# Dilated attention: score matmuls read residue-ordered copies of q, and the turns are laid out with other lengths

**Profile.** The page is one execution under the profiler, slowest core; times in us unless marked ns, Lnnn a source line. Parts: engine busy times, 40 slices in busy tenths (PEclk is TensorE's granted clock), DMA queues, the critical chain, the costliest instruction groups (busy, mean ns, idle before and its releaser), DMA issues.

```text
span 2561.5 us, 47491 instructions; the slowest of 8 cores (2550.0 to 2561.5 us)
## 1 busy us (share of the span) xinstructions
PE 2324.4 (91%) x13424; PEld 956.1 (37%) x13424; DVE 1940.4 (76%) x2854; ACT 1955.5 (76%) x2721; POOL 375.5 (15%) x355
## 2 busy tenths in 40 slices
PE   5888599999757889999899879998999999999999
PEld 2444244454412333333333323333333333333444
DVE  4888475865878778987988888889878887888432
ACT  5656477677667779799889887988899889899262
POOL 3567321222500000000000000000000000000010
PEclk9989799999758999999999999999999999999999
DMA  8851223324323976356426542654365366356483
GB/s 200 199 138 50 89 88 116 103 93 105 108 85 120 171 156 128 123 128 128 113 94 126 128 95 89 126 123 121 97 120 102 120 150 118 89 115 105 142 140 83
DMA packets 142586, 302.58 MB, mean 118 GB/s; under 512 B 32640, under 2 KB 71680, under 8 KB 140288
## 3 DMA queue, kind: packets, MB, share of 16 engines
q0 software_dynamic: 34432, 104.35, 25.4%
q1 hardware_dynamic: 107904, 195.21, 23.9%
HBM read 336.73 MB, written 67.11 MB: 158 GB/s over the span
## 4 chain that ended last, share of the span: by engine, by line
PE 70%; DVE 8%; DMA 7%; issue 7%; ACT 5%; POOL 2%; DVEq 0%; POOLq 0%; SPq 0%; another core or an unknown queue 0%; ACTq 0%
PE pb L1020 20%; PE pb L1034 12%; PE pb L597 6%; PE pb L945 6%; PE pb L974 5%; PE pb L960 4%; PE pb L958 4%; PE pb L575 3%; PE pb L998 3%; PE pb L541 2%; DMA oa<-osb 2%; POOL t L399 1%; DMA W<-w_in 1%; PE pb L248 1%; PE pb L544 1%
## 5 line engine op out<-in xcount | busy, mean ns | idle before, releaser
L1020 PE MATMUL pb<-h2T,ring 128*128 128x512 bf16 x2816 | 678.7, 382 | 13.7 <-DMA ring<-wgu 8.7
L1066 ACT ACTIVATE E<-pb 128x1024 bf16<-128x1024 f32 (+1 forms) x576 | 562.1, 976 | 109.1 <-PE pb L945 93.1
L1020 PEld LDWEIGHTS pb<-h2T,ring 128*128 128x128 bf16 x2816 | 253.2, 98 | 356.0 <-issue 98.4
L1180 DVE TENSOR_TENSOR E<-E,X 128x2048 bf16<-128x2048 bf16 x256 | 312.8, 1222 | 55.3 <-ACT X L1077 53.5
L1077 ACT ACTIVATE X<-pb 128x1024 bf16<-128x1024 f32 (+1 forms) x288 | 281.4, 977 | 86.4 <-PE pb L960 80.2
L696 POOL DMA_DIRECT2D ring<-wgu x176 | 93.3, 530 | 1708.7 <-PE pb L1020 1696.5
L1034 PE MATMUL pb<-Wd,actT 128*128 128x512 bf16 x1408 | 334.5, 381 | 6.8 <-DVE actT L1229 6.8
L1071 ACT ACTIVATE sp<-sp 128x1024 bf16<-128x1024 bf16 (+1 forms) x288 | 291.1, 1014 | 6.2 <-DVE sp L1170 5.4
L945 PE MATMUL pb<-q,kv 64*128 64x512 bf16 (+1 forms) x1152 | 225.3, 386 | 44.7 <-ACT E L1066 31.2
L1143 DVE TENSOR_SCALAR E<-E 128x2048 bf16<-128x2048 bf16 (+1 forms) x288 | 190.1, 660 | 53.8 <-ACT E L1066 53.3
L643 ACT ACTIVATE P<-pb 128x1024 bf16<-128x1024 f32 (+1 forms) x192 | 173.1, 934 | 72.7 <-PE pb L575 57.0
(11 more groups left out here) (97 smaller groups left out, 3280.4 us busy)
## 6 DMA issues: line engine op xcount, KB each, us to landing
ring<-wgu POOLq DMA_DIRECT2D x176, 512.0 KB, 5.6
kv<-kv SPq DMA_DIRECT2D x144, 256.0 KB, 3.1
xs<-x SPq DMA_DIRECT2D x32, 512.0 KB, 6.9
xr<-x SPq DMA_DIRECT2D x32, 512.0 KB, 4.3
x<-xr SPq DMA_DIRECT2D x32, 512.0 KB, 3.0
xy<-x SPq DMA_DIRECT2D x32, 512.0 KB, 3.7
out<-xy SPq DMA_DIRECT2D x32, 512.0 KB, 2.9
hT_d<-hT SPq DMA_DIRECT2D x8, 1024.0 KB, 5.9
```

The lines of the kernel that those rows point to most:

```text
L1020: m = e.matmul(K.banks[MIX.bank[(kind, n)]], lhsT=K.ring[n % 3][:, c, sl(1 if up else 0, 128)], rhs=K.h2T[t % 2][:, c, :], start=(c == 0), ...
L1066: e.activation(out=K.E[i % 4][:, par, :, seen(i)], in_=K.pb[0][:].rearrange("p (h t) -> p h t", h=2)[:, :, seen(i)], func=AF.Exp).then_inc ...
L1180: a = e.tensor_tensor(out=ei[:].rearrange("p r h t -> p r (h t)"), in0=ei[:].rearrange("p r h t -> p r (h t)"), in1=K.X[n % 2][:].rearrang ...
```

**Starting point.**

- median of 3 runs: 2563.25 us (2562.27 to 2827.85)
- profiled execution: 2563.05 us, its span 2561.5 us
- TensorE busy: 2324.4 us (91%)
- VectorE busy: 1940.4 us (76%)
- ScalarE busy: 1955.5 us (76%)
- GpSimd busy: 375.5 us (15%)
- chain that ended last, share of TensorE: 70%
- in the chain: score matmuls L575, projections L597: 3%, 6%
- exp of the dilated stage (L643), 192: 173.1 us, 934 ns each

**Computes.**

```python
SEQ = 4096; HEAD_DIM = 64; N_HEADS_DIL = 8; BLOCK = 128
DILATED_PAIRS = ((128, 1), (512, 4), (2048, 16))

def _dilated_branch(q, k, v, window, dilation):
    # Positions are regrouped by residue mod r, then a banded window of
    # window//r + 1 keys is applied inside each strided subsequence.
    r = dilation; n_back = window // dilation
    L = S // r
    def strided(t):
        t = t.reshape(B, H, L, r, Dh).transpose(0, 1, 3, 2, 4)
        ...
        return t.reshape(B, H, r, nb, BLOCK, Dh)
    qb, kb, vb = strided(q), strided(k), strided(v)
    kk, vv = with_prev(kb), with_prev(vb)
    s = jnp.einsum('bhrnqd,bhrnkd->bhrnqk', qb, kk, ...) * (Dh ** -0.5)
    ...
    p = jnp.exp(s - m)
    den = jnp.sum(p, axis=-1, keepdims=True)
    o = jnp.einsum('bhrnqk,bhrnkd->bhrnqd', p.astype(v.dtype), vv, ...) / den
```

**Modification.** Two tiles `q16` and `q4`, [128, 4096] bf16 each, are added. For each pair, ScalarE copies q into them with the tokens of each residue side by side, in four pieces of 1024 columns for each of the two dilations, 28 copies in all. The first pair has no copies at dilation 16, and its 16 units there read `qkT` as before; dilation 1 reads `qkT` as before. The score matmuls of the other units take their moving operand from the copies; the stationary operand (keys) is still read from `qkT` with its stride. A piece for pair p waits for the scores of pair p-1 that read it. The copies are the last stream of ScalarE in the turns. The lengths assumed in laying out the turns go from 0.3 to 0.75 (scores from `qkT`) or 0.35 (scores from a copy), from 0.42 to 0.5 (products) and from 0.15 to 0.2 (cross products).

```diff
--- before.py
+++ after.py
@@ -22,7 +22,7 @@
 SEMS = ("s_stop s_wcol s_anw s_qkw s_fill "
         "s_nsq s_nl s_nr s_hn s_nt s_hc s_qk s_qsq s_qsum s_ql s_qr s_qn s_wCS s_tab s_t2 s_cos s_rot s_qt s_qtc "
         "s_vs s_vc s_ident "
-        "s_ones s_sc s_ex s_mk_ s_mp s_pv s_px s_vsb s_oa_ s_ob s_cp s_ad s_dl s_de s_om "
+        "s_ones s_qs s_sc s_ex s_mk_ s_mp s_pv s_px s_vsb s_oa_ s_ob s_cp s_ad s_dl s_de s_om "
         "s_z s_E s_cl s_mk s_u1 s_F s_G s_L s_C s_X s_A s_O s_oc "
         "s_wd s_wo s_fnw s_gram s_dg s_rl s_rs s_op s_r s_sqf s_l2 s_r2 s_h2 s_trf s_h2t "
         "s_g s_gc s_eg s_lg s_si s_u s_t s_a s_dn s_y").split()
@@ -443,6 +443,22 @@
 CROSS = [u for u, a in enumerate(UNITS) if not a["last"]]
 PAIR_UNITS = len(UNITS) // 4
 
+PIECES = [(p, r, k) for p in range(4) for r in (16, 4) for k in range(4) if p or r == 4]
+PIECE_OF = {a: n for n, a in enumerate(PIECES)}
+
+
+def piece_of(u):
+
+    a = UNITS[u]
+    return PIECE_OF.get((a["p"], a["r"], a["c"] * 4 // a["r"]))
+
+
+def piece_free(n):
+
+    p, r, k = PIECES[n]
+    return max((u for u, a in enumerate(UNITS) if (a["p"], a["r"], a["c"] * 4 // a["r"]) == (p - 1, r, k)), default=-1)
+
+
 
 def unit_width(u):
     return 384 if UNITS[u]["last"] else 512
@@ -468,7 +484,7 @@
 
 
 def dil_streams():
-    S, PV, vs, ex, mk, a_ev, d_ev, a_rec, d_div, a_out, d_out = ([] for _ in range(11))
+    S, PV, vs, ex, mk, a_ev, d_ev, a_rec, d_div, a_out, d_out, qs = ([] for _ in range(12))
     mp = []
     vl, od, hl, ko, so, pf, ring, ws = ([] for _ in range(8))
     for p in range(4):
@@ -478,16 +494,17 @@
         f = unit_width(u) / 512
         k = (16, 4, 1).index(a["r"])
         p = a["p"]
-        S.append((("S", u), 0.3, [("ex", u - 2)]))
+        n = piece_of(u)
+        S.append((("S", u), 0.75 if n is None else 0.35, [("ex", u - 2), ("qs", -1 if n is None else n)]))
         ex.append((("ex", u), 0.08 + 0.9 * f, [("S", u), through(u - 4)]))
         if u % 4 == 3:
             mp.append((("mp", u), 0.1 + 2.0 * f, [("ex", u)]))
         else:
             mk.append((("mk", u), 0.05 + 0.64 * f, [("ex", u)]))
         first = a["kb"] == 0
-        PV.append((("PV", u), 0.42, [("mp" if u % 4 == 3 else "mk", u), ("vl", 3 * p + k)] + ([freed_by(u - 2)] if first else [])))
+        PV.append((("PV", u), 0.5, [("mp" if u % 4 == 3 else "mk", u), ("vl", 3 * p + k)] + ([freed_by(u - 2)] if first else [])))
         if not a["last"]:
-            PV.append((("PX", CROSS.index(u)), 0.15, [freed_by(u - 1)]))
+            PV.append((("PX", CROSS.index(u)), 0.2, [freed_by(u - 1)]))
         if a["r"] == 16:
             a_ev.append((("cp", CPS.index(u)), 0.7, [("PV", u), ("om", 8 * p - 1)]))
         else:
@@ -498,6 +515,8 @@
                 a_rec.append((("de", n), 0.6, [("dl", n)]))
                 d_div.append((("om", n), 0.7, [("de", n), ("od", n - 2)]))
                 od.append((("od", n), 2.5, [("om", n)]))
+    for n, (p, r, k) in enumerate(PIECES):
+        qs.append((("qs", n), 0.95, [("S", piece_free(n) if (p - 1, r, k) in PIECE_OF else -1)]))
     for G in range(8):
         hl.append((("hl", G), 6.0, [("vs", 12 * (G - 1) - 1)]))
         for n in range(12):
@@ -518,7 +537,7 @@
         pf.append((("pf", 1 + c), 6.0, early[:1] + [("ws", c - 2)]))
         ws.append((("ws", c), 3.1, [("pf", 1 + c)]))
     ring.append((("rg", 0), 2.0, early[:1]))
-    return {"PE": [PV, S, vs], "ACT": [a_ev, a_rec, a_out, ex], "DVE": [d_ev, d_div, d_out, mk], "POOL": [ring, mp, ws],
+    return {"PE": [PV, S, vs], "ACT": [a_ev, a_rec, a_out, ex, qs], "DVE": [d_ev, d_div, d_out, mk], "POOL": [ring, mp, ws],
             "SP": [vl, od, hl, ko, so, pf]}
 
 
@@ -568,13 +587,20 @@
         p, r, c, kb = a["p"], a["r"], a["c"], a["kb"]
         if u >= 2:
             e.wait_ge(K.s_ex, u - 1)
+        piece = piece_of(u)
+        if piece is not None:
+            e.wait_ge(K.s_qs, piece + 1)
         for j in range(2):
             n = 128 if a["last"] and j else 256
             ks = (kb + j) * 128 * r + c
+            qs = c * (S // r) + (kb + j) * 128
             for h in range(2):
+                if piece is None:
+                    q = K.qkT[sl(h, 64), p, 0, ks:ks + (n - 1) * r + 1:r]
+                else:
+                    q = (K.q16 if r == 16 else K.q4)[sl(h, 64), qs:qs + n]
                 m = e.matmul(K.pb[u % 2][:, h * 512 + j * 256:h * 512 + j * 256 + n],
-                             lhsT=K.qkT[sl(h, 64), p, 1, ks:ks + 127 * r + 1:r],
-                             rhs=K.qkT[sl(h, 64), p, 0, ks:ks + (n - 1) * r + 1:r], start=True, stop=True)
+                             lhsT=K.qkT[sl(h, 64), p, 1, ks:ks + 127 * r + 1:r], rhs=q, start=True, stop=True)
         m.then_inc(K.s_sc, 1)
 
     def project(m):
@@ -642,6 +668,14 @@
                 e.wait_ge(K.s_pv if was == "PV" else K.s_px, i + 1)
             e.activation(out=K.P[n % 4][:, :, 0:w], in_=K.pb[n % 2][:].rearrange("p (h t) -> p h t", h=2)[:, :, 0:w],
                          func=AF.Exp).then_inc(K.s_ex, 1)
+        elif kind == "qs":
+            p, r, k = PIECES[n]
+            if (p - 1, r, k) in PIECE_OF:
+                e.wait_ge(K.s_sc, piece_free(n) + 1)
+            m = r // 4
+            e.activation(out=(K.q16 if r == 16 else K.q4)[:, sl(k, 1024)].rearrange("x (c n) -> x c n", c=m),
+                         in_=K.qkT[:, p, 0, :].rearrange("x (n c) -> x c n", c=r)[:, sl(k, m), :],
+                         func=AF.Copy).then_inc(K.s_qs, 1)
         elif kind == "cp":
             u = CPS[n]
             e.wait_ge(K.s_pv, u + 1)
@@ -1404,6 +1438,7 @@
         K.rden = sbs(t, "rden", 2, [128, 512], F32)
         K.odt = sbs(t, "odt", 2, [128, 512], BF16)
         K.ones = sb(t, "ones", [128, 64], BF16)
+        K.q16, K.q4 = (sb(t, n, [128, S], BF16) for n in ("q16", "q4"))
     att.close()
     with ExitStack() as t:
 
```

**After the run.** Change in run time: +0.67%.

The changed kernel took 2584.57 us (median; 2563.25 before). The ratio is 1.0067, with a 95% interval of 1.005 to 1.0084: about 17 us slower (the medians differ by 21), where 21 us faster had been forecast. The profiled execution took 2586.37 us, its span 2584.8 us.

A forecast was written before the change was run, and what follows sets the result against it. TensorE was taken to set the pace until about 650 us. Of 39 us less TensorE work, 26 would reach the end, less 5 for copies: net about 21 us, 2542 us, with 2522 to 2562 in 8 of 10 cases.

The forecast's parts named there:

- The longer lengths for scores and products would be worth little either way: In the turns, longer assumed lengths should come nearer to what TensorE does; worth little either way, no figure given.
- The tail, behind the last projection, would keep its length: In the tail, with the projections used up and TensorE busy 13.24 of 30 us, no change in length was expected.
- The copies would take 39 us off TensorE: Dilated stage: 48 units of dilation 16 save 0.50 us each and 64 of dilation 4 save 0.24, 39 us less TensorE work.
- the same eight 256-column matmuls: Scores of two units: the same matmuls were said to take 1.61, 1.09 and 0.61 us at dilation 16, 4 and 1.
- the stride of the keys at nothing: Dilated scores: the key stride also changes, but its loads were said to hide behind the matmuls.
- 26 of the 39 us would reach the end: About 6 us in each of three residue-16 phases, limited by ScalarE, and 2 for each of four pairs at dilation 4.
- The copies would cost 5 us: 28 ScalarE copies, 29 to 60 us of an engine idle 15 to 30% of the time; 5 us charged.
- The forecast had put most copies elsewhere: Most of the ScalarE copies were expected to fit into the dilation-4 and dilation-1 stretches.
- The net gain of 21 us: Whole kernel: 26 us gained less 5 for copies, about 21 us net, giving 2542 us.
- The strongest slower case: Residue-16 phases: 2.15 us copies stand ahead of exponentials TensorE awaits, ScalarE becomes the limit; near 2578 us, no own chance.

**Why the prediction was wrong.**

The main cause of the outcome: the lengths assumed for scores and products changed the fixed order so that the last projections stood behind all 192 dilated units instead of behind 169. The loads and scalings of W_out wait for the last projection in the order of the SyncE stream. They had run beside the last units; now they stood alone in the way of the mixed stage. TensorE's wait ahead of the mixed stage grew from 11.44 to 38.49 us, and the stage started at 735.4 instead of 711.3 us. With those lengths alone, without any copy, the kernel took 45 us more than before (ratio 1.0175), with the same wait of 39.17 us; the rest of these 45 us is dilated work that ended 19 us later, with TensorE waiting more for VectorE. With the lengths kept and W_out freed from waiting for the last projection the changed kernel took 2563.03 us, level with the kernel before (0.9984, 0.9946 to 1.0023). The same division of the load stream in the kernel before changed nothing (0.9994).

Point by point:

- **The longer lengths for scores and products would be worth little either way.** This is the step that failed: they cost 45 us without the copies, and 25 with them (17 us of loss, where copies and cheap scores in the order of the old lengths gained 8). An assumed length here is no duration but a say in the order of all engines. The diff gives 0.75 to every unit without a copy, which takes in the 64 units of dilation 1, whose scores take 0.3 us in the trace (0.61 for two). In the turns TensorE then looks full in the dilation-1 stretches, and the projections, its last stream, move back: 31 of them stood among the dilation-1 units of the first three pairs before, 21 in the changed kernel. That value is not the whole of it. With the changed kernel laid out with 0.35 for dilation 1, the last projection would stand behind 181 units, with 0.35 for all scores behind 178, with 0.3 for all scores behind 160, and with the old lengths of the products as well behind 159. So the scores' lengths move it, and even a small step does. Of these orders only the one with all the old lengths was run on the chip.
- **The tail, behind the last projection, would keep its length.** It failed with the first. The forecast read the tail as dilated work alone. The chain of the kernel before already ended the tail with a W_out load of 3.82 us at 703.6 us and a wait for GpSimd, a sign that W_out was close to the limit and would show as soon as its start moved back.
- **The copies would take 39 us off TensorE.** Right in the main: two units' scores fell from 1.61 and 1.09 us (dilation 16 and 4) to 0.67 or less and 0.58, and TensorE's busy time over the span fell by 34 us. The reading behind it was loose: at dilation 16 a group is not "the same eight 256-column matmuls", as half of them have 128 columns. By width, a 256-column matmul there fell from 628 to 305 ns, against 273 at dilation 1. So the stride of q was nearly the whole cost. The forecast put the stride of the keys at nothing; their loads took 146 ns at dilation 16 against 94 at dilation 1, and what is left of the difference may be theirs, which no run shows.
- **26 of the 39 us would reach the end.** Too high in the order of the old lengths, but of the right kind: there, with all copies made, reading them instead of the strided q was worth 19 us (ratio 0.9968 instead of 1.0043).
- **The copies would cost 5 us.** Mis-sized. Their sum of 44 us was inside the 29 to 60 forecast, but made and read by nobody, in the order of the old lengths, they lengthened the kernel by 11 us (3 to 19). In the changed kernel the residue-16 stretches take dear ones (2185 ns each, 8.7 us in a stretch of 37 us), just where ScalarE was the next limit: 25.54 of 30 us before, 30.00 after. The forecast had put most copies elsewhere. How much of the 11 us arises there and how much from the places that the copies take in the order was not measured apart.
- **The net gain of 21 us.** Copies and cheap scores without the new lengths gave 8 us (0.9968, 0.9941 to 0.9995), where the sum had 21: 19 less 11. The lengths turned this gain into a loss of 17 us. The two effects do not simply add: with the new lengths in both kernels, copies and cheap scores were worth 28 us (ratio 1.0067 with them, 1.0175 without), so what they are worth depends on the order around them. The strongest slower case named in the forecast, 2578 us, came near the size by luck. ScalarE did become the full engine at dilation 16, as that case had it, but this was not the cause of the loss: the kernel with the new lengths and no copy lost more, not less.

What stays open: which part of the new order made the dilated work itself end 19 us later in the kernel with the new lengths and no copies. From 320 to 650 us TensorE there waited 21.7 us for VectorE's masks and additions, against 4.1 before, and its granted clock was 0.97 against 1.00; no run took apart whose places in the order made it so.

**What to carry to other kernels.**

When an order is laid out from assumed lengths, a change of a length is a change of the whole order: ask which low-priority work becomes the last, and what waits for it, before asking what the shorter instruction saves. Compare each assumed length with the trace, for each form by itself. Freeing the busiest engine pays only up to the next one in the same stretch. A copy that pays for it may be cheaper on an engine and in a stretch with room; no run here tried that.

**What the runs showed of the hardware.**

A stride costs the engines differently. A TensorE score matmul of 256 columns took a mean of 273 to 282 ns with q dense (dilation 1), 402 ns at a stride of 4 elements (8 bytes) and 628 ns at 16 elements (32 bytes). Its duration in a row overlaps the next one's; a whole group of eight such matmuls took 0.61 us dense and 1.09 at 4 elements. The loads of the strided keys, TensorE's stationary operand, took 94 ns dense, 114 at 4 and 146 at 16 elements. ScalarE copied 1024 columns at 8 bytes of stride in a mean of 1.17 us and at 32 bytes in 2.15, where a dense pass of that shape took 1.06 (bf16 to bf16 in SBUF, in the mixed stage). So the small stride was nearly free to ScalarE, while it made TensorE's group almost 80% longer.

The Trainium skill, page "SBUF — State Buffer", section "Door 1: The DMA port swizzle", says that SBUF has 16-byte cachelines, that at least two hits in one line are needed for full speed, and that bf16 can be strided by up to 8 elements for free. The ScalarE copies agree with the first two (1.17 us with two elements to a line, 2.15 with one in every other line); a stride of 8 was not run. TensorE's scores at 4 elements do not agree (two elements to a line, and yet 1.09 against 0.61 us), and here the measurement decides.
